# Three turnings of softmax weights, moved one weight slot up in the first mixer's order of work

### What does this kernel compute?

```python
z = h @ w_in[l]
c_q, c_kv, k_pe, hq, hf, hi, hg, g_a, g_b = jnp.split(z, offsets, axis=-1)
...
logits = jnp.einsum('bqhd,bkhd->bhqk', qb, kb).astype(jnp.float32) * scale
logits = jnp.where(mask, logits, -jnp.inf)
p = jax.nn.softmax(logits, axis=-1).astype(v.dtype)
outs.append(jnp.einsum('bhqk,bkhd->bqhd', p, vb))
...
A = jnp.einsum('bhtk,bhsk,bhtsk->bhts', qx, kx, decay)      # recurrence, within a chunk
y = jax.nn.sigmoid(g_a) * y_a + jax.nn.sigmoid(g_b) * y_b   # gates: g_a, g_b from z
```

### What does the change do?

The turnings of groups 1, 2 and 3 stood between the two weight slots of visits 2, 3 and 4. They now stand right behind the weighed values of the same visit and ahead of its scores, as those of groups 4 and 5 did already. The turning of group 0 stays where it was. The two weight slots of visits 2, 3 and 4 follow one another. The number of steps in the list is the same; banks go by place in the list, so some steps change their bank.

```diff
     for i in range(8):
         if 2 <= i < 8:
             plan.append(("misc", f"O{i - 2}"))
-        if 5 <= i < 7:
+        if 2 <= i < 7:
             plan.append(("misc", f"PT{i - 1}"))
         if i == 0:
             plan += [("misc", "S0"), ("misc", "S1")]
         elif i < 5:
             plan.append(("misc", f"S{i + 1}"))
         plan += [("misc", f"G{i}"), spare.pop(0)]
-        if 1 <= i < 5:
-            plan += [("misc", f"PT{i - 1}"), spare.pop(0)]
+        if i == 1:
+            plan += [("misc", "PT0"), spare.pop(0)]
+        elif 2 <= i < 5:
+            plan.append(spare.pop(0))
```

### Where does the old version spend its time?

The page is one execution under the profiler, slowest core; times in us unless marked ns, Lnnn a source line. Parts: engine busy times, 40 slices in busy tenths (PEclk is TensorE's granted clock), DMA queues, the critical chain, the costliest instruction groups (busy, mean ns, idle before and its releaser), DMA issues.

```text
span 1418.5 us, 20958 instructions
## 1 busy us (share of the span) xinstructions
PE 1409.1 (99%) x8226; PEld 1199.3 (85%) x8226; DVE 992.0 (70%) x1366; ACT 835.6 (59%) x1337; POOL 80.2 (6%) x86
## 2 busy tenths in 40 slices
PE   9999999999999999999999999999999999999998
PEld 8887888888888878888888888888888888888886
DVE  5698766676567987666666788676666788666665
ACT  7775555544567654555555788455545788555553
POOL 0113200000002220000000000000000000000001
PEclk9999999999999999999999999999999999999999
DMA  8754456666376445476664525567653634556661
GB/s 287 226 151 125 156 164 196 199 198 194 111 227 178 149 135 163 152 218 199 190 192 141 175 89 164 179 193 219 192 185 107 221 104 141 177 187 194 196 190 59
DMA packets 174513, 245.52 MB, mean 173 GB/s; under 512 B 18880, under 2 KB 117840, under 8 KB 174416
## 3 DMA queue, kind: packets, MB, share of 16 engines
q1 hardware_dynamic: 174224, 244.11, 55.1%
q10 hardware_dynamic: 192, 0.08, 0.0%
HBM read 243.10 MB, written 1.05 MB: 172 GB/s over the span
## 4 chain that ended last, share of the span: by engine, by line
PE 98%; DVE 1%; DMA 0%; POOL 0%; ACT 0%; issue 0%; POOLq 0%; SPq 0%; ACTq 0%
PE misc L932 21%; PE acc L570 19%; PE acc L576 19%; PE acc L573 19%; PE misc L940 11%; PE misc L664 3%; PE misc L706 1%; PE misc L672 1%; PE misc L731 1%; PE misc L883 1%; PE misc L884 1%; PE misc L881 0%; PE misc L685 0%; DVE w_lo L1482 0%; PE misc L785 0%; DMA w_raw<-in_w_in 0%
## 5 line engine op out<-in xcount | busy, mean ns | idle before, releaser
L1482 DVE TENSOR_TENSOR w_lo<-w_raw,w_hi 128x1024 fp32r<-128x1024 f32 (+2 forms) x466 | 550.8, 1204 | 219.6 <-ACT w_hi L1062 218.1
L1062 ACT ACTIVATE w_hi<-w_raw 128x1024 fp32r<-128x1024 f32 (+2 forms) x466 | 473.1, 1039 | 243.0 <-PE misc L940 107.2
L932 PE MATMUL misc<-h_both,w_hi 128*128 128x512 f32 x1280 | 312.9, 391 | 0.0
L932 PEld LDWEIGHTS misc<-h_both,w_hi 128*128 128x128 f32 x1280 | 235.0, 188 | 45.3
L570 PE MATMUL acc<-w_hi,h_both 128*128 128x512 f32 (+2 forms) x768 | 206.9, 390 | 0.3 <-ACT h_both L1101 0.3
L576 PE MATMUL acc<-w_hi,h_both 128*128 128x512 f32 (+2 forms) x768 | 198.8, 380 | 0.9 <-DVE h_both L1523 0.9
L573 PE MATMUL acc<-w_lo,h_both 128*128 128x512 f32 (+2 forms) x768 | 198.8, 380 | 0.0
L940 PEld LDWEIGHTS misc<-h_both,w_lo 128*128 128x128 f32 x1280 | 164.1, 191 | 6.3
L940 PE MATMUL misc<-h_both,w_lo 128*128 128x256 f32 x1280 | 166.0, 283 | 0.0
L576 PEld LDWEIGHTS acc<-w_hi,h_both 128*128 128x128 f32 x768 | 140.7, 188 | 28.9 <-DVE h_both L1523 2.1
L573 PEld LDWEIGHTS acc<-w_lo,h_both 128*128 128x128 f32 x768 | 140.8, 188 | 27.7 <-DVE w_lo L1482 0.2
(11 more groups left out here) (237 smaller groups left out, 1178.5 us busy)
## 6 DMA issues: line engine op xcount, KB each, us to landing
w_raw<-in_w_in SPq DMA_DIRECT2D x112, 512.0 KB, 4.6
w_raw<-in_w_gate SPq DMA_DIRECT2D x176, 256.0 KB, 3.1
w_raw<-in_w_up SPq DMA_DIRECT2D x176, 256.0 KB, 3.7
w_raw<-in_w_down SPq DMA_DIRECT2D x88, 512.0 KB, 4.1
w_raw<-in_w_out SPq DMA_DIRECT2D x40, 512.0 KB, 3.5
w_raw<-in_w_in SPq DMA_DIRECT2D x16, 336.0 KB, 4.4
w_raw<-in_w_proj_a SPq DMA_DIRECT2D x8, 512.0 KB, 4.1
w_raw<-in_w_proj_b SPq DMA_DIRECT2D x8, 512.0 KB, 3.9
```

The lines of the kernel that those rows point to most:

```text
L932: mm = pe.matmul(bank[:, :], w_hi[:, r, cols], h_both[:, tile, :, :].rearrange("p u t -> p (u t)"), start=tile == 0, stop=tile == KD - 1)
L1062: act.activation(w_hi[:, g % RING, 0:w], w_raw[:, g % RING, 0:w], ACT.Copy)\
L1482: dve.tensor_tensor(w_lo[:, g % RING, 0:w], w_raw[:, g % RING, 0:w], w_hi[:, g % RING, 0:w].bitcast(F32), ALU.subtract)\
```

### What were the times without the change?

| What | before |
|---|---|
| Median of three runs | 1420.57 us (1420.09 to 1420.77) |
| The profiled execution's own time | 1420.29 us |
| Its span in the trace | 1418.5 us |
| TensorE busy | 1409.1 us (99%) |
| VectorE busy | 992.0 us (70%) |
| ScalarE busy | 835.6 us (59%) |
| Share of the chain that ended last: TensorE | 98% |
| Line 664 in that chain (all turnings) | 3% |
| TensorE's granted clock | 0.998 of full speed |

### What was expected?

The prediction took TensorE to bound the kernel where the change acts. Handover prices of -0.07 to +0.13 us a move gave -0.4 to +0.8 us for three moves in two layers; forecast 1420.8 us, within 1419.0 to 1422.8.

### Did it help?

New time over old: 1.0031, so close to no change.

The kernel after takes 1425.43 us (median of 7 runs, 1423.86 to 1425.66) against 1420.46 us before (1420.09 to 1420.77, 7 runs): 5.0 us more. The ratio is 1.0031, with a 95% interval of 1.0019 to 1.0043, so the change made the kernel slower.

A forecast was written before the change was run, and what follows sets the result against it.

The forecast's parts named there:

- TensorE bounds the kernel, 25.00 of 25.00 us busy, no wait to take away: First layer, 111 to 136 us: TensorE is always busy, so removing a wait cannot pay; the same matrix work remains.
- the margin: VectorE's read of visit 1's cell copy ends at 110.26 us, scores 3 start about 111.17 us: 0.9 us later.
- -0.07 to +0.13 us for a move: Summed handover price on TensorE for each moved turning; -0.4 to +0.8 us for three moves in two layers.
- The three terms that were priced: Per move on TensorE: turning +0.15 us, second slot's first four products -0.02, scores -0.20 to 0.
- The scores of group 3 need not wait for VectorE's cell copy: Scores 3 take over the bank of visit 1's cell copy, read 0.9 us before they start; no TensorE wait.
- ScalarE takes a weight half later; that is slack: ScalarE gets its turned weights earlier and takes a weight half later; this was claimed as slack, with no cost given.
- The other side: VectorE, late by a weight half behind the gate copy, stalls TensorE 1 to 2 us twice per layer: about 1425; slower 0.11.

### Why was the prediction wrong?

The prediction was 1420.8 us, within 1419.0 to 1422.8, and most likely no change; the kernel took 1425.43 us and is slower.

**The main cause.** The place of a turning in the list also tells ScalarE how many weight slots to round before it copies that turning out. Moved up one slot, three turnings ask for one slot less. In visits 2 and 4 the rounding thus held back falls between the softmax and the gate copy (1.15 us of the chain), and the next rounding, behind the gate copy, comes late. VectorE waits 0.87 and 0.75 us for such a rounding, and its row up to the read of the bank with the weighed values of group 3 grows from 30.80 to 32.63 us. TensorE's turning of group 5, which needs that bank, waits 1.46 us; just ahead of it TensorE waits 0.55 us for ScalarE's late copy of the turning of group 4. With the roundings put back and all else as in the kernel after, the kernel took 1420.39 us; with the roundings made late and all else as before, 1425.73 us; with the new order and both roundings ahead of the gate copy, 1420.42 us.

**"TensorE bounds the kernel, 25.00 of 25.00 us busy, no wait to take away": right for that stretch.** Those visits stayed full in the kernel after. What it leaves out is that VectorE sets the pace as well by visit 6 (the margin, below).

**"-0.07 to +0.13 us for a move": nearly right in size.** A changed visit takes 0.12 us less (8.54 to 8.42 us). The three terms that were priced come to -0.07 us as measured: 0.59 us for 0.44 for the turning, 0.91 for 0.94 for the slot's first products, 0.87 for 1.06 for the scores, which are at the lower end of their range. The other 0.05 us lies in the other products of the weight slots, which had no price. The gain was worth nothing in the end: even with the roundings in time the kernel gave back what the three visits gained (0.36 us in the first layer), all but 0.08 us of it, in visit 6.

**"The scores of group 3 need not wait for VectorE's cell copy": right.** The read ended 0.7 us ahead of them (110.60 and 111.32 us).

**"ScalarE takes a weight half later; that is slack": the step that failed.** It put the delay at nothing and read no row for it. For TensorE it holds: none of its listed waits in the kernel after is for a half of a weight slot. For VectorE it does not. VectorE needs the rounded half for its remainder, and it takes its remainders in a fixed order ahead of its softmax work and of its reads of the banks. It was busy 21.99 of the 25 us from 111 to 136 us before the change, and two waits of 0.87 and 0.75 us stayed in its line until the end of the loop.

**The margin was read in the wrong visit.** The prediction found 0.9 us between VectorE's read and TensorE's need in visit 2. In visit 6 of the kernel before, VectorE had read the bank at 140.75 us and the turning of group 5 began at 140.94 us, with 0.15 us the least distance that any other kernel showed. TensorE's row shows no idle time there, yet nothing was to spare. For the same reason a cheaper order on TensorE could hardly pay: with the roundings put back into the new order VectorE's row up to that read took 30.78 us, before 30.80.

**The other side was named, with its time.** A weight half behind the gate copy, VectorE late at a bank, TensorE standing in two places of each layer, about 1425 us: that is what happened, and it was given 0.11. The rows to decide it were there: 140.75 beside 140.94 us, and, in ScalarE's row of visit 2, a gate copy of 1.24 us (two pieces in one row) at 119.24 us, right behind the softmax and ahead of a rounding.

**Part of the loss is the clock.** Of the 5.0 us about 1.4 are TensorE at half its clock behind the waits of the first layer in the profiled run; the last section has it.

### What carries over to other kernels?

Where a list of work sets more than one engine's order, moving an entry moves whatever else is counted from its place (look-ahead, splits, bank turns); read off what each engine will do earlier or later, not only the engine that bounds. A TensorE without idle time does not say that its helpers have slack: put the end of each helper's read beside the start of the work that needs it, through to the end of the loop, and take the smallest difference as the margin. If such an order is wanted all the same, the look-ahead has to be given back by hand, as two added lines did here (1420.39 us), and even then the second engine may keep the gain.

### What did the runs show of the hardware?

A short stop was followed by a stretch at half the clock, and so cost more than its length. In the profiled run of the kernel after, TensorE did 0.66 us of work between 140.5 and 143.0 us in the first layer, and its granted clock, 1.00 until then, is 0.50 from 144.0 to 146.5 us, that is 1.2 instead of 2.4 GHz. Four products of 512 columns took 2.08 us there, against 1.20 us in the second layer, where about the same stop (0.66 us of work between 521.0 and 523.5 us) was followed by a granted clock of 1.00. From the turning of group 5 to the weighed values of group 5 it is 5.58 us in the first layer (143.08 to 148.66) and 4.13 us in the second (523.57 to 527.70): the half clock costs about 1.4 us, and the clock does not fall every time. The kernel with the old order and the late rounding did the same in its profiled run: 0.79 us of work between 140.5 and 143.0 us, then a granted clock of 0.51 from 144.0 to 146.5 us in the first layer, and 1.00 throughout in the second. The four kernels without such a stop kept 1.00 from 136.0 to 146.5 us. The windows of the second layer, kernel after:

```profile
521.00:523.50 2.50, 0.66 (x8) 0.42 (x8) 2.49 (x5) 1.52 (x3) 0.20 (x1) 1.00 0.75 234
523.50:524.50 1.00, 0.93 (x27) 0.80 (x29) 0.94 (x2) 0.27 (x1) 0.92 (x2) 1.00 0.94 352
524.50:527.00 2.50, 2.50 (x31) 2.07 (x25) 1.53 (x2) 2.40 (x6) 1.89 (x1) 1.00 0.26 71
```

The Trainium skill, "TensorE: Matmul & The Clock Gate", section "Part 1: The HAM clock gate", says that a monitor of TensorE's recent activity grants one of two clocks, 1.2 and 2.4 GHz; the two levels agree with the rows here (0.50 and 1.00). The seven runs of the kernel after lie in two groups, 1423.86 to 1424.23 us (three) and 1425.43 to 1425.66 us (four), about 1.4 us apart. That fits runs without and with one such stretch, and the mean granted clock of each run points the same way: 0.999, 0.999 and 0.998 in the lower group, 0.998, 0.998, 0.997 and 0.997 in the upper. But the only trace is of a run of the upper group, so it stays a likely reading.
